# A decoder block on eight cores: projections and transposed sparse outputs evacuated by VectorE

## The diff under test

The steps 'hc' go from ScalarE's program to VectorE's, in all blocks of all sequences. In blocks Q = 1 to 3 the projections of the sparse stage are evacuated by VectorE alone; so are block 1's projections that are woven into the stick-breaking stage of block 0. Block 0's own projections stay shared by both engines.

```diff
 KINDS = {
-    'act': ('nq', 'nr', 'pa', 'ga', 'ce', 'sa', 'nx', 'hr', 'hc', 'se', 'sl', 'sx', 's2',
+    'act': ('nq', 'nr', 'pa', 'ga', 'ce', 'sa', 'nx', 'hr', 'se', 'sl', 'sx', 's2',
...
-            'sd', 'nf', 'na', 'k1', 'k2', 'k3', 'kc', 'h1', 'h2', 'h3', 'h4', 'sm', 'so', 'sq', 's4',
+            'sd', 'nf', 'na', 'k1', 'k2', 'k3', 'kc', 'h1', 'h2', 'h3', 'h4', 'hc', 'sm', 'so', 'sq', 's4',
...
-            fills = [(p_projs(b, Q, RN, ['dve', 'act']) + p_projqk(b, Q, range(nh), RN, ['dve', 'act']), 0.0, 0.85)]
+            fills = [(p_projs(b, Q, RN, ['dve', 'act'] if Q == 0 else ['dve']) + p_projqk(b, Q, range(nh), RN, ['dve', 'act'] if Q == 0 else ['dve']), 0.0, 0.85)]
...
-                units += [cu[0]] + ([] if early else [p_norm1(b, 4 * Q + 4 + il, RS) for il in R4]) + p_projn(b, Q + 1, RS, ['act', 'dve'] if Q == 0 else ['dve']) + cu[1:]
+                units += [cu[0]] + ([] if early else [p_norm1(b, 4 * Q + 4 + il, RS) for il in R4]) + p_projn(b, Q + 1, RS, ['dve']) + cu[1:]
...
-            elif kind == 'hc':
-                Q, g = ix
-                if b > 0:
-                    down_read(a, b - 1)
-                else:
-                    a.wait_ge(*done('p2', 0))
-                a.wait_ge(*done('ht', b, Q, g))
-                a.copy(mixT[:, 2 * g:2 * g + 2, 512 * Q:512 * Q + 512], psb(bank).rearrange("p (a b) -> p a b", a=2)).then_inc(sems['hc'], 1)
...
+            elif kind == 'hc':
+                Q, g = ix
+                if b > 0:
+                    down_read(v, b - 1)
+                else:
+                    v.wait_ge(*done('p2', 0))
+                v.wait_ge(*done('ht', b, Q, g))
+                v.copy(mixT[:, 2 * g:2 * g + 2, 512 * Q:512 * Q + 512], psb(bank).rearrange("p (a b) -> p a b", a=2)).then_inc(sems['hc'], 1)
```

## The program it belongs to

```python
u = _rms_norm(h, norm1_w)
q_n, kc, vc, ks, vs, kw, vw, g_lin, q_s, k_s, v_s = _split_cols(u @ w_in)
o_nsa = _nsa(...)             # 8 heads: compressed, selected-block and 512-wide window attention, gated
o_sb = _stick_breaking(...)   # 8 heads: z = q k / 8; a = exp(log_sigmoid(z) + sum of later log_sigmoid(-z)); a @ v
mixed = jnp.concatenate([_head_rms_norm(o_nsa, w_n), _head_rms_norm(o_sb, w_s)], axis=-1)
h = h + mixed @ w_out
up = causal_depthwise_conv3(_rms_norm(h, norm2_w) @ w_up) + conv_b
gate, val = up[..., :D_FF], up[..., D_FF:]
h = h + (jax.nn.silu(gate) * val) @ w_down
return _rms_norm(h, final_norm_w)
```

## Baseline

| | before |
|---|---|
| time, median of 3 runs | 5402.47 us (5402.15 to 5962.74) |
| profiled execution: time, span | 5396.73 us, 5395.1 us |
| spans of the 8 cores | 5352.3 to 5395.1 us |
| TensorE busy | 4909.6 us (91%) |
| ScalarE busy | 3508.5 us (65%) |
| VectorE busy | 3066.5 us (57%) |
| GpSimd busy | 917.8 us (17%) |
| granted TensorE clock, mean | 0.974 |

### One profiled run, no edit

One profiled execution on the slowest core, in us unless ns is written; L12 is line 12 of the kernel. 1 busy time (PEld: TensorE's weight loads), 2 busy tenths in 40 slices (PEclk: granted clock), 3 DMA queues, 4 the chain that ended last, 5 costly groups with the idle time before them and its releaser, 6 DMA issues.

```text
span 5395.1 us, 95104 instructions; the slowest of 8 cores (5352.3 to 5395.1 us)
## 1 busy us (share of the span) xinstructions
PE 4909.6 (91%) x33344; PEld 2371.5 (44%) x33344; DVE 3066.5 (57%) x4797; ACT 3508.5 (65%) x4563; POOL 917.8 (17%) x983
## 2 busy tenths in 40 slices
PE   5888898999998888899999888889999998898998
PEld 3544443444454444344445444334444553433443
DVE  4555455757555535575755554557566556365574
ACT  3788897434377888743447788864345788886342
POOL 1000011524000001152300000115230000012331
PEclk9999999999999999999999999999999999999999
DMA  6332132745433303374553221336454313134653
GB/s 118 70 52 52 22 89 75 125 99 95 111 64 52 61 13 89 92 115 97 95 112 66 46 58 17 102 92 104 102 117 100 70 23 60 40 107 90 106 90 72
DMA packets 160700, 426.11 MB, mean 79 GB/s; under 512 B 19100, under 2 KB 19612, under 8 KB 155974
## 3 DMA queue, kind: packets, MB, share of 16 engines
q0 software_dynamic: 111456, 244.87, 28.9%
q1 hardware_dynamic: 48784, 175.17, 9.9%
HBM read 597.68 MB, written 67.11 MB: 123 GB/s over the span
## 4 chain that ended last, share of the span: by engine, by line
PE 72%; DVE 8%; ACT 8%; issue 6%; DMA 5%; POOL 0%; DVEq 0%; ACTq 0%; SPq 0%; POOLq 0%
PE ps L277 71%; ACT arena L290 8%; DVE arena L296 4%; DMA arena<-w_in_r 2%; DVE arena L304 1%; DMA arena<-x 1%; PE ps L280 1%; DVE arena L300 1%; DMA arena<-w_up_r 1%; DVE arena L293 1%; DVE arena L313 1%; DMA arena<-posT 0%; DVE arena L310 0%; DMA arena<-w_tb_r 0%; ACT arena L293 0%
## 5 line engine op out<-in xcount | busy, mean ns | idle before, releaser
L277 PE MATMUL ps<-arena 128*128 128x512 bf16 (+12 forms) x31904 | 4833.2, 315 | 409.0 <-ACT arena L290 207.2
L277 PEld LDWEIGHTS ps<-arena 128*128 128x128 bf16 (+5 forms) x31904 | 2284.9, 102 | 2908.8 <-issue 1294.7
L290 ACT ACTIVATE arena<-ps 128x1024 bf16<-128x1024 f32 (+6 forms) x2486 | 2079.3, 876 | 581.1 <-PE ps L277 554.6
L290 ACT ACTIVATE arena<-arena 128x1024 bf16<-128x1024 bf16 (+8 forms) x1488 | 1023.8, 693 | 833.0 <-DVE arena L296 523.5
L296 DVE TENSOR_TENSOR arena<-arena 128x1024 bf16<-128x1024 bf16 (+10 forms) x1248 | 745.1, 606 | 619.7 <-ACT arena L290 559.4
L304 DVE SCALAR_TENSOR_TENSOR arena<-ps,arena 128x1023 f32<-128x1023 f32 x704 | 898.5, 1281 | 235.9 <-ACT arena L290 205.5
L290 ACT ACTIVATE arena<-ps,arena 128x1024 f32<-128x1024 f32 x352 | 422.9, 1203 | 418.9 <-PE ps L277 390.3
L296 POOL TENSOR_TENSOR arena<-arena 128x1024 bf16<-128x1024 f32 (+1 forms) x224 | 513.4, 2292 | 564.6 <-DVE arena L296 396.6
L296 DVE TENSOR_TENSOR arena<-ps,arena 128x512 f32<-128x512 f32 (+2 forms) x592 | 346.6, 596 | 414.4 <-PE ps L277 399.9
L300 DVE TENSOR_SCALAR arena<-ps 64x512 bf16<-64x512 f32 (+2 forms) x506 | 288.5, 572 | 504.7 <-PE ps L277 501.2
L319 POOL DMA_DIRECT2D arena<-w_in_r x256 | 135.8, 531 | 2059.3 <-PE ps L277 2030.2
(11 more groups left out here) (27 smaller groups left out, 207.0 us busy)
## 6 DMA issues: line engine op xcount, KB each, us to landing
arena<-w_up_r POOLq DMA_DIRECT2D x352, 256.0 KB, 4.3
arena<-x SPq DMA_DIRECT2D x128, 512.0 KB, 4.4
arena<-w_in_r POOLq DMA_DIRECT2D x256, 256.0 KB, 4.2
out<-arena SPq DMA_DIRECT2D x128, 512.0 KB, 5.3
arena<-w1r POOLq DMA_DIRECT2D x16, 2048.0 KB, 15.5
arena<-out SPq DMA_DIRECT2D x64, 512.0 KB, 4.8
arena<-w_down_r POOLq DMA_DIRECT2D x88, 256.0 KB, 4.9
arena<-w_tb_r POOLq DMA_DIRECT2D x16, 1024.0 KB, 8.4
```

The costliest lines, as they stand in the source:

```text
L277: return self.e.matmul(out, lhsT=lhsT, rhs=rhs, start=start, stop=stop, skip_group_check=skip)
L290: return self.e.activation(out=out, in_=in_, func=func, **kw)
```

## Expected

TensorE and ScalarE both nearly full in attention, TensorE carrying most of the chain, ScalarE limiting in stretches. 15 to 30 us back, less 5 to 10 us more waiting for VectorE: about 15 us gained, 5387 us, range 5350 to 5425.

## On the chip

About level: a run takes 0.48% less time than it did.

The changed kernel takes 0.9952 of the time before (95% interval 0.9933 to 0.9972): 5376.3 to 5379.2 us against 5402 to 5408 us. That is a gain of 26 us, clear of the noise and within 2%.

The account below looks back on a forecast made before the run.

Parts of the forecast that it names:

- ScalarE's relief: In the four attention parts, 65 to 80 us leave ScalarE, but only 15 to 30 us come back.
- the waits for VectorE: Projection banks are freed in VectorE's order, with only two in the sparse stage; TensorE waits perhaps 5 to 10 us more.
- the terms of its sum: Attention parts: 15 to 30 us back from ScalarE, against 5 to 10 us more waiting for VectorE; about 15 us gained.
- The size of the moved work: Per sequence, copies (8 us), v casts and split evictions: 16 to 20 us off ScalarE; VectorE gets some 70 us in all.
- if they shrink by a tenth, and the stretches that run at ScalarE's pace lose their own share: Attention parts: TensorE's waits for ScalarE fall by a tenth, ScalarE-paced stretches lose their moved work; 15 to 30 us back.
- TensorE's waits for ScalarE: 44.5 us in the first attention part, 178 us in four; taken to shrink by a tenth.
- named as a danger alone: VectorE's masks, sums and products come later, ScalarE's inputs wait, the new order fits worse: 5440 us, still within 2%.

Follow-up runs that it names:

- the first four experiments: Against the kernel before, on one chip: engines changed with order kept, 1.0029; new order with old engines, 1.0023; copies alone, 0.9973; projections of blocks 1 to 3 alone, 0.9952.

## Looking back

### Why the prediction was right, and what it got wrong

**The main cause.** The gain of 26 us comes from a small part of the change: block 1's projections, which are woven into block 0's stick-breaking stage, leave ScalarE. That part alone took 0.9947 (0.9924 to 0.9970) of the time before, as much as the whole change with 0.9952. It shortened block 0 from 132.5 to 126.8 us, some 23 us in four sequences, and that stage of block 0, from ScalarE's first to its last ln pass, from 44.7 to 38.3 us. The other projections, those woven into the sparse stages of blocks 1 to 3, moved alone, took 24.2 us from ScalarE and gained nothing (1.0029, interval 0.9984 to 1.0073).

**The verdict and the range: right.** It forecast 5387 us, 15 us gained, in a range of 5350 to 5425 us; 5378 us came out. It argued that ScalarE's relief would come back only in part since TensorE carries most of the chain, and that it would outweigh the waits for VectorE. The total bears this out, but the time did not come back by the terms of its sum, as shown below; that the total came out this near is in part luck.

**The size of the moved work: too small.** It counted 16 to 20 us per sequence off ScalarE and 70 us in all onto VectorE. ScalarE's busy time fell by some 90 us (3509.5 to 3419.5 us on core 5 with the changed engines in another order), 22.5 us per sequence, and VectorE's rose by 100 us. It had counted six casts of v per sequence where nine moved, and a part of the 15 evictions of 64x512 where all moved; and one of the five evictions of 128x512 took 2.44 us, not 0.63.

**Where it would be gained: wrong.** The step that failed is the sum "if they shrink by a tenth, and the stretches that run at ScalarE's pace lose their own share". It spread the gain over the attention part in proportion to the work moved. The traces show it in one block of four; blocks 2 and 3, 552 us of each sequence, gained nothing. In the long blocks' stick-breaking stages all projections had been VectorE's before, so nothing was there to move. The stage that had such work left was block 0's, where ScalarE was busy for 40.7 of 44.7 us. Relief alone did not shorten it: with all moved instructions on VectorE but the order of before kept, ScalarE was busy for only 31.5 us in this stage, and it still took 45.2 us.

**The waits: about as forecast, and not the gain.** The prediction had TensorE's waits for ScalarE shrink by a tenth and those for VectorE grow by 5 to 10 us. With the changed engines in another order, on four cores, the waits for ScalarE fell from 215.1 to 196.0 us (9%), and those for VectorE rose from 174.5 to 191.9 us, more than forecast. The two nearly cancel, while the same cores' mean span fell by 30 us. So the difference of the two, from which the forecast was built, is not where the time came from. With the order of before kept, the waits for VectorE grew from 175.2 to 204.5 us on the slowest core, and the kernel was slower than before, 1.0029 (1.0009 to 1.0050).

**The order: named as a danger alone, it was a condition.** The new order with the old engines was slower too, 1.0023 (1.0004 to 1.0043), and with yet another order the changed engines gained again, 0.9938 (0.9920 to 0.9956).

**The clock: missed.** The prediction took TensorE's own work as fixed. These are means of the cores whose matmul records are complete, against the same cores before, for the same 33,344 matmuls:

| kernel | cores | span, us | TensorE busy | TensorE idle |
|---|---|---|---|---|
| all projections alone | 6 | -24.9 | -13.8 (4903.4 to 4889.6) | -11.1 |
| block 1's woven projections alone | 3 | -23.9 | -16.4 (4899.0 to 4882.6) | -7.4 |
| changed engines, another order | 3 | -28.7 | -22.2 (4906.5 to 4884.3) | -6.5 |

So over half of the gain is shorter matmuls. The granted clock rose with it, from 0.9755 to 0.9776 on the first row's cores; as an estimate, 0.0021 of 5381 us is 11 of its 13.8 us. In block 0 of one core before, TensorE was granted 0.50, which is 1.2 instead of 2.4 GHz, for ten microseconds, right after ten in which it had been busy for 6.78. The Trainium skill, "TensorE: Matmul & The Clock Gate", section "HAM oscillation — how this bites in real kernels", describes gaps of TensorE's that cost twice, as idle time and as slow matmuls after them; the trace agrees here, but not at every gap: after another ten microseconds with TensorE busy for 6.95, twenty microseconds earlier, the clock was 1.00. What shortened the gaps, ScalarE's relief itself or the order planned with it, no run tells apart.

**The copies.** Moved alone they gave 0.9973 (0.9957 to 0.9989), and 7.0 us or 0.13% by the cores' mean span. They cost VectorE 0.68 us for 1024 columns where ScalarE took 1.01 us, while VectorE takes 0.69 us for a projection's 512 columns where ScalarE takes 0.59 us. The Trainium skill, "VectorE: DVE Perf Modes", section "Why PSUM operands drop a tier", says that fp32 read from PSUM goes at the regular rate and that the two-element mode is the most a PSUM operand gets; by that the bf16 copy should take about half the time per column, and the trace agrees (0.67 against 1.34 ns). In the whole change the copies add nothing that could be measured beyond the projections. Why, the runs don't settle.

### What to carry to other kernels

Look for the stage in which the engine to be relieved is nearly full and still has foreign work, and try that alone: 39.8 us moved there gave the whole 0.5%, 24.2 us moved elsewhere gave nothing. Where a scheduler orders the steps, an assignment and its order must be changed and judged together; either alone made this kernel slower by 0.2 to 0.3%. An eviction that splits its rows over several tiles counts by its pieces, here two to four of 0.59 us. And before a gain is put down to waits, compare TensorE's busy time before and after: the same matmuls were 14 to 22 us shorter.

### What the hardware showed that was not expected

The time of these kernels goes with the mean granted clock. Mean span of the cores and granted clock, over all executions' dies with no core under 0.968 (before: on the chip of the first four experiments; on the other two 5380.2 and 5382.5 us):

| kernel | mean span, us | granted clock |
|---|---|---|
| engines changed, order kept | 5397.3 | 0.9728 |
| sparse-stage projections alone | 5392.4 | 0.9748 |
| new order, old engines | 5391.9 | 0.9757 |
| old engines, another order | 5384.0 | 0.9755 |
| before | 5380.7 | 0.9754 |
| copies alone | 5373.7 | 0.9754 |
| all projections alone | 5359.3 | 0.9768 |
| block 1's woven projections alone | 5357.1 | 0.9783 |
| the changed kernel | 5354.8 | 0.9782 |
| changed engines, another order | 5352.6 | 0.9785 |

From before to the changed kernel the clock rose by 0.0028. As an estimate, 0.0028 of 5381 us is 15 us of the 26 us, if TensorE set the pace throughout. That the clock causes that part, rather than goes along with shorter gaps, was not tested apart; kernels between 5373.7 and 5391.9 us at practically one clock (0.9754 to 0.9757) show that it is not all.
